# Last attention stage in units of two heads and both query blocks

### Which function is being tuned?

```python
def sliding_window_attention(h, positions, w_in, w_out, q_gain, k_gain, sinks):
    qkv = h @ w_in                      # 1024 q, 128 k, 128 v
    ...
    q = rms_norm_2(q, q_gain)           # over each head's 64
    k = rms_norm_2(k, k_gain)
    q = apply_partial_rope(q, ...)      # the first 16 of each 64
    k = apply_partial_rope(k, ...)
    ...
    scores = jnp.einsum('bntkgd,bnskd->bnkgts', qb, k_band) * (HEAD_DIM ** -0.5)
    mask = (k_pos >= 0) & (k_pos <= q_pos) & (q_pos - k_pos < WINDOW)   # blocks of 128 queries, window 128
    scores = jnp.where(mask, scores, -jnp.inf)
    m = jnp.maximum(jnp.max(scores, axis=-1, keepdims=True), sink)
    p = jnp.exp(scores - m)
    probs = p / (jnp.sum(p, axis=-1, keepdims=True) + jnp.exp(sink - m))
    o = jnp.einsum('bnkgts,bnskd->bntkgd', probs, v_band)
    return o.reshape(b, s, 1024) @ w_out
```

### What does the change do?

The unit of work becomes two heads with both query blocks, 8 units in place of 16 pairs. The projections are multiplied by the gain and rotated straight from the accumulators (VectorE), and ScalarE squares them; the heads' norm factor is worked out beside that. For queries it is applied as the scale of the instruction that adds the mask and takes the least of the scores; for keys it is applied when the keys are doubled. GpSimd keeps one power per part. The probabilities are divided by their sum before the transposes. In the values product the values are stationary and the transposed probabilities stream, so that the mixed heads come out transposed and are split straight from the accumulator. The output projection goes by chunks: unit u is chunk u, and all its products stand behind it. The weights of the output projection are in four tiles of 2 chunks by 1024 columns.

```diff
-                o_tiles["sw"] = out_tiles(i["sw_w_out_2"][0], OUT_SECOND)
+                o_tiles["sw"] = [tile(2, 1024, [(0, 2, 0, 1024, rows(i["sw_w_out_2"][0], 2 * c, 2, 0, 1024))]) for c in range(4)]
             ff_tiles.append(ffn_tiles(gu2[l, 1, :, 0:FF], gu2[l, 1, :, FF:2 * FF], dn2[l, 1]))
 
...
         def slide_order():
-            back = [("k_norm",), ("k_turn",), ("q_norm", 0), ("q_turn", 0), ("q_norm", 1)]
-            after = [2, 6, 6, 10, 10]
-            for n in range(len(sw_pairs)):
-                if n == 6:
-                    back.append(("q_turn", 1))
-                    after.append(10)
-                back.append(("pair", PAIR0["sw"] + n))
-                after.append(max(10, n + 1))
-            back += [("finish", PAIR0["sw"] + len(sw_pairs), n) for n in range(2)]
-            return beside(project_steps("sw") + OUT_STEPS, back, after + [17, 17])
+
+            project = project_steps("sw")
+            out = project[:4] + [("k_norm",)] + project[4:6] + [("k_scale",), ("q_norm", 0)] + project[6:7]
+            out += [("k_turn",), ("q_turn", 0)] + project[7:8] + [("q_scale", 0), ("score", 0)] + project[8:9]
+            out += [("score", 1), ("scale", 0)] + project[9:]
+            out += [("turn", 0), ("q_norm", 1), ("score", 2), ("scale", 1), ("q_turn", 1), ("value", 0), ("turn", 1),
+                    ("score", 3), ("scale", 2)]
+            for u in range(1, 7):
+                if u == 1:
+                    out.append(("q_scale", 1))
+                out += [("value", u), ("out", u - 1), ("turn", u + 1)]
+                if u + 3 < 8:
+                    out.append(("score", u + 3))
+                if u + 2 < 8:
+                    out.append(("scale", u + 2))
+            return out + [("value", 7)]
...
@@ -976,27 +978,95 @@
                         out_step("sb", step)
...
+            def slide_scores(u):
+
+                hf = u // 4
+                w.wait_ge(heads_v, ("k", 0))
+                w.wait_ge(heads_a, ("q", hf, u % 4 // 2))
+                wait_bank(4)
+                wait_bank(5)
+                for t in range(NT):
+                    a, nk = SEEN[t]
+                    for k in range(2):
+                        part = slice(HD * k, HD * k + HD)
+                        last = e.matmul(ps[:, 4 + k, a:a + nk], qkT[part, u, P * t:P * t + P], qkT[part, 8 + hf, 0:nk],
+                                        start=True, stop=True)
+                last.then_inc(*scored.inc(("sw", u)))
...
+            def slide_turn(u):
+                pr = sw_probs[:, u % 3]
+                w.wait_ge(scaled, u)
+                for t, b in ((1, TURNED), (0, SUM)):
+                    wait_bank(b)
+                    a, nk = SEEN[t]
+                    for k in range(2):
+                        for c in range(nk // P):
+                            last = e.transpose(ps[:, b, k * nk + c * P:k * nk + (c + 1) * P], pr[:, k, a + c * P:a + (c + 1) * P], ident)
+                    last.then_inc(*probs_turned.inc(("sw", u, t)))
...
+            def slide_values(u):
+
+                prT, col = sw_probsT[:, u % 2], 1024 + P + HD * (u // 4)
+                w.wait_ge(probs_a, ("sw", u))
+                w.wait_ge(probs_v, ("sw", u))
+                w.wait_ge(*evacuated("sw", 0, 1))
+                wait_bank(SUM)
+                for c in range(NT):
+                    for k in range(2):
+                        part = slice(HD * k, HD * k + HD)
+                        last = e.matmul(ps[part, SUM, P * c:S], proj[:, c, col:col + HD], prT[:, k, S * c:S + P * c],
+                                        start=c == 0, stop=c == 1)
+                last.then_inc(*summed.inc(("sw", u)))
...
+            def slide_out(c0, n_chunks):
+                for n in range(2):
+                    for t in range(NT):
+                        b = 2 * n + t
+                        for c in range(c0, c0 + n_chunks):
...
+                            wait_split(tile_, k)
+                            w.wait_ge(lo_turned, ("mixsw", c))
+                            if c == 0:
+                                wait_bank(b)
+                            last = passes(ps[:, b, :], hT_hi[:, c, P * t:P * t + P], hT_lo[:, c, P * t:P * t + P],
+                                          hi[:, k, 512 * n:512 * n + 512], lo[:, k, 512 * n:512 * n + 512], c == 0, c == 7)
...
@@ -1081,6 +1151,15 @@
                     for q in range(4, KC):
                         turn(t_, q)
                     norm(t_)
+                if m == "sw":
+                    for k in ended(m, g, n, half_):
+                        slide_squares(g, k)
+                    if g == 0:
+                        for k in ended(m, g, n, half_):
+                            w.wait_ge(rstd, t_.name)
+                            e.activation(proj[:, k, 1024 + P:1024 + 2 * P], ps[:, (2 * g + k) % 3, P:2 * P], ACT.Copy,
+                                         scale=t_.r[:, k:k + 1]).then_inc(*proj_a.inc((m, g, k)))
+                    return
...
+            def slide_squares(g, t):
+
+                a, n = (P * t, P) if g == 0 else (512 * (2 * g - 1 + t) - S, 512)
+                w.wait_ge(proj_v, ("sw", g, t))
+                e.activation(sw_squares[:, a:a + n], ps[:, (2 * g + t) % 3, 0:n], ACT.Square
+                             ).then_inc(*(heads_squared.inc(t) if g == 0 else proj_a.inc(("sw", g, t))))
...
@@ -1273,19 +1355,53 @@
                         out_step("sb", step)
...
+            def slide_exps(u):
+                pr, st = sw_probs[:, u % 3], sw_stats[:, u % 3]
+                neg, den, extra, extra_e = (st[:, 4 * n:4 * n + 4] for n in (0, 1, 3, 4))
+                w.wait_ge(sink_summed, (u, "extra"))
+                e.activation(extra_e, extra, ACT.Exp).then_inc(*sink_exped.inc(u))
+                for t in range(NT):
+                    a, nk = SEEN[t]
+                    for k in range(2):
+                        n = 2 * t + k
+                        last = e.activation(pr[:, k, a:a + nk], pr[:, k, a:a + nk], ACT.Exp, bias=neg[:, n:n + 1], scale=-1.0,
+                                            accum_out=den[:, n:n + 1])
...
+            def slide_heads(g, t):
...
+                w.wait_ge(rotated_v, "sin")
+                n, col, gvec = (2, 1024, qk_gain[:, HD:2 * HD]) if g == 0 else (8, 512 * (g - 1), qk_gain[:, 0:HD])
+                m = proj[:, t, col:col + n * HD].rearrange("p (h d) -> p h d", h=n)
+                e.tensor_tensor(m, ps[:, (2 * g + t) % 3, 0:n * HD].rearrange("p (h d) -> p h d", h=n), view(gvec, [[0, n], [1, HD]]),
+                                ALU.mult).then_inc(*proj_v.inc(("sw", g, t)))
+                a, b = (sw_rope[:, S * (2 * g + t) + P * k:S * (2 * g + t) + P * k + 16 * n] for k in range(2))
+                halves_ = view(m, [[HD, n], [8, 2], [1, 8]])
...
+                e.tensor_tensor(a.rearrange("p (h b f) -> p h b f", h=n, b=2), halves_,
+                                view(sincos[:, 8 * t:8 * t + 8], [[0, n], [0, 2], [1, 8]]), ALU.mult)
+                e.tensor_tensor(b.rearrange("p (h b f) -> p h b f", h=n, b=2), crossed,
+                                view(rope_sin[:, 16 * t:16 * t + 16], [[0, n], [8, 2], [1, 8]]), ALU.mult
...
+                e.tensor_tensor(m[:, :, 0:16], a.rearrange("p (h f) -> p h f", h=n), b.rearrange("p (h f) -> p h f", h=n), ALU.add
+                                ).then_inc(*normed_v.inc((g, t)))
...
+
...
                 for t in range(NT):
...
+                    a = P * t if part == 0 else 512 * (2 * part - 1 + t) - S
+                    w.wait_ge(*((heads_squared, t) if part == 0 else (proj_a, ("sw", part, t))))
+                    last = e.tensor_reduce(ss[:, t], sw_squares[:, a:a + n * HD].rearrange("p (h d) -> p h d", h=n), AX_X, ALU.add)
...
+                e.scalar_tensor_tensor(out=mean, in0=ss, scalar=1.0 / HD, in1=view(sw_r2, [[1, NT], [0, n]]), op0=ALU.mult,
+                                       op1=ALU.mult).then_inc(*normed_v.inc((part, "mean")))
...
+                e.tensor_scalar(mean, mean, EPS, None, ALU.add).then_inc(*normed_v.inc((part, "eps")))
...
+            def slide_factors_end(part, h0, n, factor):
+                mean, out_ = (a[:, :, h0:h0 + n] for a in (head_mean, neg_r))
...
+                e.scalar_tensor_tensor(out=out_, in0=mean, scalar=factor, in1=view(T["sw"].r, [[1, NT], [0, n]]), op0=ALU.mult,
+                                       op1=ALU.mult).then_inc(*heads_scaled.inc(part))
...
+            def slide_tops(u):
...
+                for t in range(NT):
+                    a, nk = SEEN[t]
+                    mask = const[:, C_SWMASK + P * (1 - t):C_SWMASK + P * (1 - t) + nk]
+                    for k in range(2):
+                        n = 2 * t + k
+                        last = e.tensor_tensor_reduce(out=pr[:, k, a:a + nk], in0=ps[:, 4 + k, a:a + nk], in1=mask,
```

(150 more changed lines are left out.)

187 lines of the change are left out of this document (86 added, 101 removed).

### What did one profiled run look like?

How to read it: one execution, slowest core, us unless ns; L and a number is a source line. 1 busy time by engine, 2 the same in 40 slices (tenths; PEclk the granted TensorE clock), 3 DMA queues, 4 the chain that set the end, 5 groups by cost and what they waited for, 6 DMA issues and landing times.

```text
span 1740.2 us, 26208 instructions
## 1 busy us (share of the span) xinstructions
PE 1683.7 (97%) x11293; PEld 1530.8 (88%) x11293; DVE 942.8 (54%) x1221; ACT 771.2 (44%) x956; POOL 100.9 (6%) x159
## 2 busy tenths in 40 slices
PE   7999999999999999999999889999999997999999
PEld 6887999989889998899998779999999986789998
DVE  4555555565655555654565545545655566555454
ACT  4444433454454443543346654343534443344432
POOL 1110000020100000100000000000000016000000
PEclk9999999999999999999999999999999997799999
DMA  8423555653345555455553416555556542135552
GB/s 280 120 97 98 193 177 188 188 176 97 98 131 176 191 185 178 146 193 178 186 171 127 136 53 205 181 192 179 169 187 193 179 161 97 49 108 184 190 175 96
DMA packets 201693, 274.35 MB, mean 158 GB/s; under 512 B 14068, under 2 KB 160586, under 8 KB 201578
## 3 DMA queue, kind: packets, MB, share of 16 engines
q1 hardware_dynamic: 201438, 272.64, 48.6%
q10 hardware_dynamic: 140, 0.04, 0.0%
HBM read 271.53 MB, written 1.13 MB: 157 GB/s over the span
## 4 chain that ended last, share of the span: by engine, by line
PE 92%; DVE 4%; ACT 2%; issue 1%; DMA 1%; ACTq 0%; SPq 0%; DVEq 0%
PE ps L581 27%; PE ps L582 27%; PE ps L583 27%; PE ps L768 3%; PE ps L789 3%; PE ps L778 2%; DVE w_lo L1324 1%; PE ps L943 1%; DVE hT_lo L1333 1%; PE ps L591 1%; DVE x L1431 0%; DMA work<-in_t_table 0%; ACT w_hi L1032 0%; ACT work L1148 0%; PE ps L729 0%
## 5 line engine op out<-in xcount | busy, mean ns | idle before, releaser
L1324 DVE TENSOR_TENSOR w_lo<-raw,w_hi 128x2048 fp32r<-128x2048 f32 (+1 forms) x252 | 577.0, 2291 | 503.4 <-ACT w_hi L1032 502.5
L581 PE MATMUL ps<-hT_hi,w_hi 128*128 128x256 f32 x2432 | 693.9, 285 | 0.0
L582 PE MATMUL ps<-hT_lo,w_hi 128*128 128x256 f32 x2432 | 688.2, 283 | 0.0
L583 PE MATMUL ps<-hT_hi,w_lo 128*128 128x256 f32 x2432 | 688.2, 283 | 0.0
L1032 ACT ACTIVATE w_hi<-raw 128x2048 fp32r<-128x2048 f32 (+1 forms) x252 | 480.8, 1909 | 427.2 <-PE ps L583 423.4
L581 PEld LDWEIGHTS ps<-hT_hi,w_hi 128*128 128x128 f32 x2432 | 466.1, 192 | 3.5 <-issue 0.5
L582 PEld LDWEIGHTS ps<-hT_lo,w_hi 128*128 128x128 f32 x2432 | 466.1, 192 | 3.3 <-issue 0.5
L583 PEld LDWEIGHTS ps<-hT_hi,w_lo 128*128 128x128 f32 x2432 | 466.0, 192 | 0.0
L581 PE MATMUL ps<-w_hi,ffT 128*128 128x512 f32 x528 | 208.9, 396 | 0.0
L582 PE MATMUL ps<-w_lo,ffT 128*128 128x512 f32 x528 | 208.6, 395 | 0.0
L583 PE MATMUL ps<-w_hi,ffT 128*128 128x512 f32 x528 | 208.5, 395 | 0.0
(11 more groups left out here) (169 smaller groups left out, 1261.7 us busy)
## 6 DMA issues: line engine op xcount, KB each, us to landing
raw<-in_ffn_w_gate_up SPq DMA_DIRECT2D x176, 512.0 KB, 4.6
raw<-in_ffn_w_down SPq DMA_DIRECT2D x44, 1024.0 KB, 4.9
raw<-in_w_gate SPq DMA_DIRECT2D x44, 512.0 KB, 4.0
raw<-in_w_up SPq DMA_DIRECT2D x44, 512.0 KB, 5.0
raw<-in_w_down SPq DMA_DIRECT2D x22, 1024.0 KB, 4.8
raw<-in_w_in SPq DMA_DIRECT2D x18, 1024.0 KB, 5.4
raw<-in_sb_w_in SPq DMA_DIRECT2D x12, 1024.0 KB, 5.1
raw<-in_w_o SPq DMA_DIRECT2D x16, 512.0 KB, 4.3
```

Source lines behind the costliest of these rows:

```text
L581: e.matmul(o, a_hi, b_hi, start=start, stop=False)
L582: e.matmul(o, a_hi, b_lo, start=False, stop=False)
L583: return e.matmul(o, a_lo, b_hi, start=False, stop=stop)
L1324: e.tensor_tensor(lo, r, hi.bitcast(F32), ALU.subtract).then_inc(*lo_split.inc(n))
```

### How fast was the old version?

| | before |
|---|---|
| median of 3 runs | 1742.47 us (1740.23 to 1742.83) |
| profiled execution, its time | 1741.98 us |
| profiled execution, span | 1740.2 us |
| TensorE busy | 1683.7 us (97%) |
| TensorE weight load busy | 1530.8 us (88%) |
| VectorE busy | 942.8 us (54%) |
| ScalarE busy | 771.2 us (44%) |
| GpSimd busy | 100.9 us (6%) |
| chain that ended last: TensorE's share | 92% |
| mean granted TensorE clock | 0.978 |

### Faster or slower?

Run time went down by 0.5%.

The changed kernel takes 1733.19 us (median of 4 runs, 1728.88 to 1735.03) against 1742.22 us of before (4 runs, 1740.23 to 1742.83). The ratio is 0.995 (95% interval 0.9937 to 0.9963): 9 us less.

A forecast was written before the change was run, and what follows sets the result against it. TensorE was taken to set the end almost everywhere, so only its time in the sliding-window stage counts. The terms 22 + 7 + 3 + 1.5 - 4 - 5 - 4 gave 20 us less: 1722 us, range 1708 to 1737.

The forecast's parts named there:

- 18 back from the clock: Sliding-window stage, TensorE's clock: 22 us back from the stretch at 0.50, less 4 us for new stretches at the low clock.
- 5 back from waits: Sliding-window stage, TensorE's waits: 7 us and 3 us back, less 5 us of waits in attention before the first output chunk.
- 2.5 of more work: Sliding-window stage, TensorE's work: 4 us more for values over eight units, less about 1.5 us for dropped transposes of mixed heads.
- The low clock goes: Up to 1504 us, after TensorE's idle stretch: 39.8 us of work at clock 0.50 would take about 20, giving back 22.
- The stall goes: Between 1452 and 1462 us, TensorE waits for the heads' norms and rotations; removing this gives back some 7 us.
- later 3: Later in the sliding-window stage: TensorE's waits for the last pairs and their turn give back perhaps 3 us.
- 5 us of new waits: Between last projection and first output chunk, some 12 us of attention alone: VectorE's norms, scores and scaling cost 5 us of waits.
- Low clock between the new chunks of the output projection: Unit loop: about 4.3 us of attention per unit against 12 products of 0.23 costs 4 us of low-clock stretches.
- The values cost half a microsecond more per unit: Values product: streaming 256 and 128 columns for two heads takes 1.7 us, so 4 us more for eight units.
- The other side: Unit loop: long attention drops the clock in each unit, output chunks run at half speed, about 1755 us; slower given 0.08.

### Why the direction was right and the size was wrong

The main cause of the measured outcome: the change takes the heads' norm factor off the way to the attention, and with it goes the wait of 4.4 us that the kernel before had ahead of the transposes of the heads. But in the new order of work five splits of weight tiles (1.9 us each on ScalarE and 2.3 on VectorE) stand in these engines' lists ahead of steps that TensorE waits for next. By the trace of the changed kernel 18.4 us of TensorE's waits in the sliding stage stand behind them: three waits of 2.8, 2.8 and 3.7 us for copies of transposed probabilities in the loop over the units, 5.8 for the first scaling of probabilities and 3.3 for the copy of the transposed keys. (The stage runs from the last operand of its first projection to the last additions to x; it took 120.65 us before and 112.28 after.) A further wait of 3.6 us, ahead of the first values, has no split ahead of it: ScalarE's copy of the transposed queries stands behind the exponentials of a later unit. In the kernel before the two largest waits were 4.4 and 3.2 us. Behind the waits of 2.8 us and more the granted clock falls to 0.50, where an output product takes 0.43 us and not 0.23. With the three splits inside the loop done in full, but behind the steps that TensorE needs, the kernel took 1718.12 us in place of 1733.19; with the two earlier ones moved alone it took 1723.01. All five moved together were not run. So the gain was 9 us, and not the 20 that was forecast (1722).

The forecast can be put in three sums, which come to 20.5 us (taken as 20): 18 back from the clock (22, less 4 for stretches at the low level), 5 back from waits (7 and 3, less 5 of new ones), and 2.5 of more work (4, less 1.5). The stage shows 7.5 back from the clock, 10.3 lost to waits and 11 of less work, which come to 8.2 of its 8.4 us. Clock and waits alone would have made the kernel some 3 us slower. What turned the direction, in these rows, is less work that the forecast had as more, so the right direction owes a part to luck.

Point by point:

- *The low clock goes, which gives back 22 us.* It went only in part. The stage lost 27.7 us to the clock before ((1 - 0.77) x 120.65) and 20.2 after ((1 - 0.82) x 112.28), 7.5 us less. The stretch of 42 us at 0.50 became several short ones, one behind each long wait.
- *The stall goes, which gives 7 and later 3, against 5 us of new waits.* This is the step that failed: the 5 us of new waits, with the low clock that follows them. The stage has 10.3 us more of TensorE without work (24.2 against 13.9), not 5 less. The term of 5 was taken from VectorE having much to do at once. What decided was the order: an engine that walks a fixed list and reaches a split of 2.3 us whose high part is not ready yet (VectorE stood 3.83 us for one) holds up everything behind it. When the three splits in the loop were done at other places, VectorE's busy time stayed (63.36 and 63.61 us) and the stage shrank by 15.3 us. Besides, of the stall that the forecast put down to norms and rotations only 4.4 us were a wait for the heads; behind it stood a wait of 3.2 us for the first exponentials, and at the like place, ahead of the first transposes of probabilities, the changed kernel waits 5.8.
- *Low clock between the new chunks of the output projection, 4 us.* There was more of it, and the reason given for it was wrong: it was put down to 4.3 us of attention between two chunks. At the high clock this attention takes 2.4 us (0.66, 0.88 and 0.88). With the waits out of the loop, by the splits cut to 2 columns or moved, the same attention between the same chunks runs at a granted clock of 1.00 for 36 and 40 us on end. What let the clock fall in the loop were the waits.
- *The values cost half a microsecond more per unit, 4 us in all.* Wrong in sign. Scores and values were each priced at 1.7 us by products of two heads on the same rows; they take 0.88 and 0.87. In a unit the two heads lie on different halves of the array and start together. When every product was made to use all rows and columns, they took 1.48 and 1.47 us. With the transposes of the mixed heads gone, the stage's work at the high clock fell from about 79 to about 68 us.
- *The other side: attention lets the clock fall in every unit, about 1755.* It did not come; with the waits gone the loop ran at 1.00.

The less work did not make the gain by itself either: with all rows and columns in use, so with the work back at about 78 us, the kernel took 1731.5 us, no longer than the changed one, because the stage's clock was 0.91 and not 0.82. Why it was higher is not settled, but the waits are not the whole of it. Both kernels have waits of 5.8 us (5.7 in this one) and 3.6 us ahead of the loop; from the end of the first to the first output chunk the granted clock is 0.63 in the changed kernel (13.9 us) and 0.89 in this one (13.3 us). In the loop two waits are a little shorter, 2.34 us for 2.8, and of these two equal waits the first was followed by output products at 0.23 us, the second by about six at 0.43. So waits may weigh less where the array's whole width was busy around them, or it may matter when they fall; no run here separates the two.

### What carries over to other kernels?

Where engines walk fixed lists, look in each list at what stands ahead of the step that another engine waits for next: three splits of 2.3 us, of tiles that are first needed about four units later, cost 15 us together here, through the waits and the clock behind them. Spread such work in pieces behind the urgent steps before thinking about how much of it there is. When you price a change by rows of the old kernel, check whether the new products lie on the same rows and columns of the array; and count a wait of TensorE with the slow products that follow it.

### What did the runs show of the hardware?

Two fp32 products on different halves of TensorE's array overlap: 8 score records took 0.93 us on 64 rows each and 1.48 us on 128, with the same streamed columns. The order of the two heads in the program made no difference (0.93 us both ways): the records of the two halves started 0.007 us apart with the heads alternated and 0.013 us apart with all of one head's products listed first, where a later product on the free half started ahead of an earlier one on the busy half. On the same 64 rows, in the kernel before, two heads' products of 256 columns started 0.22 us apart. The Trainium skill, "TensorEngine Tiling (Array Packing)", section "Key Properties", says that different tiles of the array can load weights and multiply in parallel; this trace agrees for the products, with 0.93 against 1.48 us.

Waits of 2.8 us in the changed kernel's loop were followed by products at the low level (1.2 GHz, 0.43 us for 512 columns against 0.23), and about ten output products ran so before the high level (2.4 GHz, 0.23 us) was back. The Trainium skill, "TensorE: Matmul & The Clock Gate", section "What's actually happening", describes the throttled clock as the default, which activity releases. The trace agrees for the output products, which came back to 0.23 us. It is not the whole story for attention with a pair's two heads on the same rows: in the kernel before, TensorE was busy 39.8 of 42 us with such products and transposes, and the granted clock stayed at 0.50.
